# The opening of a state-space stage: input copies, turned matrices and loads in another order

**Trace summary.** How to read it: one execution, slowest core, us unless ns; L and a number is a source line. 1 busy time by engine, 2 the same in 40 slices (tenths; PEclk the granted TensorE clock), 3 DMA queues, 4 the chain that set the end, 5 groups by cost and what they waited for, 6 DMA issues and landing times. The chain is left out here.

```text
span 3911.8 us, 66237 instructions
## 1 busy us (share of the span) xinstructions
PE 3693.7 (94%) x19155; PEld 3056.3 (78%) x19156; DVE 2286.2 (58%) x4791; ACT 1213.9 (31%) x2712; POOL 1544.7 (39%) x1253
## 2 busy tenths in 40 slices
PE   7999999999999497999994999999999999999998
PEld 6888888888888486888883878888787877888886
DVE  5656565656566583566668645453536467453673
ACT  4333333323333252222222323333232332322332
POOL 2223232323232100000001757666667677676553
PEclk9999999999999598999995999999999999999999
DMA  4000000000000113333324756564656577564664
GB/s 138 22 24 29 21 32 21 32 21 32 23 31 20 63 33 124 129 134 132 135 101 152 226 173 201 166 209 129 207 152 205 166 230 225 166 188 129 205 192 113
DMA packets 175624, 463.03 MB, mean 118 GB/s; under 512 B 18048, under 2 KB 30276, under 8 KB 175048
## 3 DMA queue, kind: packets, MB, share of 16 engines
q1 hardware_dynamic: 145176, 362.77, 27.4%
q0 software_dynamic: 30400, 99.68, 10.8%
HBM read 341.25 MB, written 121.67 MB: 118 GB/s over the span
## 5 line engine op out<-in xcount | busy, mean ns | idle before, releaser
L2128 DVE CAST w_hi<-w_raw 128x2048 fp32r<-128x2048 f32 x192 | 301.5, 1570 | 655.3 <-ACTq L2276 346.6
L2332 PE MATMUL e_bank<-w_hi,e_xT_hi 128*128 x1520 | 615.0, 405 | 42.6 <-DVE w_lo L2130 22.8
L2333 PE MATMUL e_bank<-w_lo,e_xT_hi 128*128 x1520 | 603.0, 397 | 0.0
L2334 PE MATMUL e_bank<-w_hi,e_xT_lo 128*128 x1520 | 603.0, 397 | 0.0
L2130 DVE TENSOR_TENSOR w_lo<-w_raw,w_hi 128x2048 fp32r<-128x2048 f32 x192 | 508.7, 2650 | 6.6
L810 PE MATMUL a_bank<-a_w_hi,a_xT_hi 128*128 128x512 f32 (+1 forms) x1280 | 499.5, 390 | 13.6 <-DVE a_xT_lo L583 9.9
L812 PE MATMUL a_bank<-a_w_hi,a_xT_lo 128*128 128x512 f32 (+1 forms) x1280 | 484.2, 378 | 0.0
L811 PE MATMUL a_bank<-a_w_lo,a_xT_hi 128*128 128x512 f32 (+1 forms) x1280 | 481.7, 376 | 0.0
L2332 PEld LDWEIGHTS e_bank<-w_hi,e_xT_hi 128*128 128x128 f32 x1520 | 288.5, 190 | 119.9 <-issue 57.2
L2192 POOL DMA_INDIRECT x_dram<-ys,icol x95 | 247.4, 2605 | 266.9 <-ACTq L2279 252.0
L2334 PEld LDWEIGHTS e_bank<-w_hi,e_xT_lo 128*128 128x128 f32 x1520 | 288.0, 190 | 68.3
(11 more groups left out here) (414 smaller groups left out, 6863.1 us busy)
## 6 DMA issues: line engine op xcount, KB each, us to landing
w_raw<-in_w_gate SPq DMA_DIRECT2D x64, 1024.0 KB, 5.6
w_raw<-in_w_up SPq DMA_DIRECT2D x64, 1024.0 KB, 6.2
w_raw<-in_w_down SPq DMA_DIRECT2D x64, 1024.0 KB, 5.7
a_x<-in_x SPq DMA_DIRECT2D x32, 512.0 KB, 3.7
m_x<-in_x SPq DMA_DIRECT2D x32, 512.0 KB, 4.4
x_dram<-m_x SPq DMA_DIRECT2D x32, 512.0 KB, 2.6
xn_dram<-m_xn SPq DMA_DIRECT2D x32, 512.0 KB, 2.9
w_raw<-x_dram SPq DMA_DIRECT2D x32, 512.0 KB, 5.4
```

The lines of the kernel that those rows point to most:

```text
L2128: V.tensor_copy(w_hi[:, part, :], raw[r][:]).then_inc(w_hi_ready, 1)
L2332: nc.tensor.matmul(out[:], lhs_hi[:, k, :], hi, start=k == 0, stop=False)
L2333: nc.tensor.matmul(out[:], lhs_hi[:, k, :], lo, start=False, stop=False)
L2334: ins = nc.tensor.matmul(out[:], lhs_lo[:, k, :], hi, start=False, stop=k == blocks - 1)
```

**Old kernel.**

- median of 3 runs: 3909.61 us (3907.55 to 3917.47)
- profiled execution, its own time: 3913.75 us
- its span: 3911.8 us
- TensorE, VectorE, ScalarE, GpSimd busy: 94%, 58%, 31%, 39%
- mean granted TensorE clock: 0.965
- last work before the stage's barrier: the store of `mix` is issued: 1302.03 us
- first instructions of the stage: 1305.74 us
- first transposes of the next quad: 1389.94 us
- TensorE busy, 1300 to 1320, to 1340, to 1360 us: 1.01, 2.82, 11.77 us
- granted clock in the same three: 0.50, 0.50, 0.50 (0.91 from 1360 to 1380)

**Computes.**

```python
def s5_mixer(u, a_re, a_im, b_re, b_im, c_re, c_im, d_skip, log_dt, glu_w, glu_b):
    ...
    a_bar = jnp.exp(a * dt)
    b_mat = lax.complex(b_re.astype(f32), b_im.astype(f32))
    b_bar = ((a_bar - 1.0) / a)[..., None] * b_mat
    bu = jnp.einsum('bsgh,gph->bsgp', uf.astype(jnp.complex64), b_bar)
    a_seq = jnp.broadcast_to(a_bar, bu.shape)
    _, states = lax.associative_scan(_ssm_combine, (a_seq, bu), axis=1)
    c_mat = lax.complex(c_re.astype(f32), c_im.astype(f32))
    y = jnp.einsum('bsgp,ghp->bsgh', states, c_mat).real + d_skip.astype(f32).reshape(SSM_GROUPS, SSM_GROUP) * uf
    ...
```

**Patch.** ScalarE's copies out of PSUM for the first pair of groups come ahead of that pair's 16 turned matrices, and the second pair's ahead of its own 16; the first split of `w_out` moves behind both pairs. VectorE computes the powers and the factors `cr`, `ci` before it waits for the constants. `ident`, `b1`, `b2`, `c1`, `c2` are loaded first, then `u`, then `swap`, `idt` and `dskip`, on a semaphore of their own. TensorE waits for the constants at its start, and for the coefficients only ahead of the transposes of `zz`. Later quads keep their order, except for the place of TensorE's wait for the coefficients.

```diff
@@ state_space @@
-        LOADS = [(ident, io["ident"]), (swap, io["swap"]), (idt, io["idt"]), (dskip, io["dskip"]),
-                 (b1, io["b1"]), (b2, io["b2"]), (c1, io["c1"]), (c2, io["c2"])]
+        LOADS = [(b1, io["b1"]), (b2, io["b2"]), (ident, io["ident"]), (c1, io["c1"]), (c2, io["c2"])]
+        LATER = [(swap, io["swap"]), (idt, io["idt"]), (dskip, io["dskip"])]
@@ block.sync @@
             for t in range(CT):
                 sp.dma_start(u[:, t], u_v[t]).then_inc(u_in, 16)
+            for dst, src in LATER:
+                sp.dma_start(dst[:], src).then_inc(later_in, 16)
@@ block.scalar @@
-            def turn(i):
-                for e in range(QUAD):
+            def turn(i, groups):
+                for e in groups:
                     for n in range(LEVELS):
                         nc.scalar.activation(turned[:, e * LEVELS + n, :], swap[:], ACT.Copy,
                                              scale=qi[:, n, bass.ds(i * QUAD + e, 1)]).then_inc(turned_ready, 1)
...
-            act.wait_ge(consts_in, ALL_IN)
-            act.wait_ge(levels_ready, 1)
-            turn(0)
-            split_w(0)
...
                         nc.scalar.activation(rg[e][:], B1[:, 0:2 * P].rearrange("p (k n) -> p k n", k=2), ACT.Copy)\
                             .then_inc(bank1.free, 1)
+                    if i == 0:
+                        act.wait_ge(later_in, 16 * len(LATER))
+                        act.wait_ge(levels_ready, 1)
+                        turn(0, pair)
                     for e in pair:
                         (B0, bank0), (B1, bank1), (B2, bank2), _ = banks_of(e)
                         bank2.wait_full(act, i, 0)
                         nc.scalar.activation(st[e][:, PAD:PAD + CH], B2[:, 0:CH], ACT.Copy).then_inc(bank2.free, 1)
+                if i == 0:
+                    split_w(0)
                 split_w(2 * i + 1)
@@ block.vector @@
-            dve.wait_ge(consts_in, ALL_IN)
-
-            flat = lambda a: a[:].rearrange("p g h -> p (g h)")
-            chain(V.tensor_scalar(flat(b2), flat(b2), sign[:, 0:1], None, ALU.mult))
-            chain(V.tensor_scalar(flat(c1), flat(c1), sign[:, 0:1], -1.0, ALU.mult, ALU.mult))
-            chain(V.tensor_scalar(flat(c2), flat(c2), -1.0, None, ALU.mult))
             dve.wait_ge(sin_done, 2)
...
             cmul(cr[:], ci[:], ex[:], pi[:, 1, :], t2[:, 0:G], t1[:, 0:G], en[:], en2[:])
 
+            dve.wait_ge(consts_in, ALL_IN)
+
+            flat = lambda a: a[:].rearrange("p g h -> p (g h)")
+            chain(V.tensor_scalar(flat(b2), flat(b2), sign[:, 0:1], None, ALU.mult))
+            chain(V.tensor_scalar(flat(c1), flat(c1), sign[:, 0:1], -1.0, ALU.mult, ALU.mult))
+            chain(V.tensor_scalar(flat(c2), flat(c2), -1.0, None, ALU.mult))
...
             dve.wait_ge(pads_set, QUAD + 2)
+            dve.wait_ge(later_in, 16 * len(LATER))
@@ block.tensor @@
-            pe.wait_ge(coeffs, 1)
+            pe.wait_ge(consts_in, ALL_IN)
...
                 pe.wait_ge(group_copied[e], i + 1)
-                if e == 0:
-                    pe.wait_ge(coeffs, i + 1)
                 bank0.wait_free(pe, i, second)
...
                 bank1.wait_free(pe, i, 2 * second)
+                if e == 0:
+                    pe.wait_ge(coeffs, i + 1)
                 for k in range(2):
                     ins = nc.tensor.transpose(B1[:, k * P:(k + 1) * P], zz[j][:, e, 8 * k:8 * k + 8, :], ident[:])
```

More of the change, by code:

```diff
@@ L1000, in state_space @@
         consts_in = sem("s_consts_in")
-        u_in = sem("s_u_in")
+        u_in, later_in = sem("s_u_in"), sem("s_later_in")
         y_out = sem("s_y_out")
@@ L1102, in quad @@
                     act.wait_ge(steps_ready, (i + 1) * QUAD * LEVELS)
-                    turn(i + 1)
+                    turn(i + 1, range(QUAD))
                 for e in range(QUAD):
```

**Predicted.** TensorE was taken to set the state-space stage's time, waiting for ScalarE's `rg`. First state matmuls 20.6 us earlier, less 0.5 before the level steps, gave about 20 us saved: 3890 us, between 3885 and 3897.

**After the run.** The kernel needs nearly the same time, 0.44% less.

The changed kernel takes 3898.33 us, the median of 17 runs (3888.12 to 3906.84). The kernel before, timed beside it and now also 17 times, takes 3915.77 us (3907.55 to 3922.41). The ratio is 0.9956 with a 95% interval of 0.9948 to 0.9964, which is 17 us less (14 to 20). The profiled execution took 3902.30 us, with a span of 3900.3 us and a mean granted clock of 0.966.

What follows compares the result with a forecast made beforehand.

Steps and rivals of the forecast that it cites:

- TensorE no longer waits behind ScalarE's queue: State-space stage's opening: the first pair's copies go ahead of `turn(0)` and the `w_out` split, ending TensorE's wait for `rg`.
- The inputs: Opening: GpSimd's copies of `u` at 1.46 us per group, loads perhaps 1 us earlier, second group copied at about 1325.
- the first state matmuls 20.6 us earlier: Opening of the state-space stage: first state matmuls go at about 1327.6 in place of 1348.23.
- are through before TensorE is: First pair: levels come near 1332.6, its 16 turned matrices take 4.7 us, ending before TensorE's 11.3 us at half clock.
- the prediction reckoned 0.5: Before the level steps: pair two's 16 turned matrices and the later split of `w_out` cost about 0.5 us.
- What comes after should move as a whole: Behind the first state matmuls: later work moves along and nothing behind the stage overlaps, so about 20 us reaches the end.

**Why the prediction was near on the gain and wrong about the time.**

The prediction said 3890 us, 3885 to 3897, from a kernel of 3909.6 us: about 20 us less. Measured were 3898.3 us, outside the range, and 17 us less (14 to 20). Of the 8.3 us by which the forecast missed, 6.2 lie in the base that the gain was taken off and 2.2 in the gain. The base was mis-sized, and so was what becomes of the gain behind the opening; the wait that the change takes away was named rightly.

**The main cause of the gain is that TensorE no longer waits behind ScalarE's queue, and it was foretold.** The stage works on groups in quads, and each quad in two pairs. Before, TensorE had its first transposes done and then stood 18.12 us for ScalarE's copy `rg`, which was queued behind 32 turned matrices (9.45 us) that in turn waited for VectorE's levels. With ScalarE's order changed alone the first quad was 17.43 us shorter; with the loads, VectorE's order and TensorE's waits changed alone it was 4.05 us shorter; together they make 21.48 us, and the whole change has 21.39 us (84.20 to 62.81). A second execution of each kernel gives 21.44 us. The second part pays because VectorE's levels stay on the chain: ScalarE's first turned matrix comes at 27.0 us into the stage in place of 31.1.

**The range failed first by its base.** It was built on three runs with a median of 3909.61 us, which themselves spanned 10 us. Over 17 runs the kernel before has a median of 3915.77 us. A range of 12 us left no room for that. Against the base of 17 runs the same forecast of 19.6 us less would have been 3896.2 us.

**The inputs came earlier than the prediction had it.** The prediction had the first state matmuls 20.6 us earlier; they came 22.67 us earlier, at 19.8 us into the stage in place of 42.5. It had put about 0.8 us for ScalarE's copies between the second group's transposes and the first state matmuls. In the trace there is nothing between them: the first group's copies are made from 1329.22 on, and the second group's transposes run from 1329.55 to the first state matmuls at 1330.88. Those transposes also took 1.3 us and not 1.8, and the rest of the 2.1 us is that GpSimd's copies of `u` came earlier by more than reckoned.

**The step that the first pair's turned matrices "are through before TensorE is" failed, and cost little.** They ended at 1342.81, TensorE's part at 1341.97, because TensorE had started sooner; the second pair's transposes then waited 0.61 us for a block `tg` that VectorE adds up behind the matrices made from ScalarE's. The clock also rose 17.1 us after the first state matmuls, where it had been 15.3. From the first states to the next quad 1.3 us of the 22.67 were given back, where the prediction reckoned 0.5. So the 21.39 us of the trace are near the 20.1 us forecast partly by luck, as 2.1 us too few in one term and 0.8 us too few in the other work against each other.

When the clock happened to rise early, TensorE was done with the first pair 7.06 us after its start and waited 5.09 us: the first quad was then 62.42 us long, only 0.39 us shorter. A faster TensorE would win little there. Even in that execution VectorE had the second pair's matrices ready only at 1350.06, 0.9 us before TensorE reached the levels at 1350.98.

**The step "What comes after should move as a whole" failed in the profiled execution.** Behind the first quad nothing is changed but the place of one wait, yet the granted clock fell to the half (1.2 GHz) in the second quad, 4.8 us after its first transposes, and stayed down about 10 us with TensorE at work throughout; that quad took 41.90 us in place of 37.29. So 21.39 less 4.61 gives the 16.78 us by which the stage was shorter. A second execution of the same changed kernel had no fall, and its stage took 175.34 us in place of 180.34, 21.45 us under a second execution of the kernel before. The fall is therefore not a fixed part of the change. The Trainium skill, "TensorE: Matmul & The Clock Gate", Part 1: The HAM clock gate, has the point at which the clock changes vary between runs of one kernel, because the gate's timing doesn't restart with the kernel, and puts it at half a microsecond either way. The traces agree that it varies, but by far more: the clock of the changed kernel rose 17 us after the first state matmuls in one execution and 3 us in the other.

**What took the gain from 21.4 to 17 us in the timed runs is still open.** Their interval, 14 to 20, leaves out 21.4. By falls of the clock alone it would take nearly one in each execution of the changed kernel (4.0 us missing, 4.6 us each, an estimate from these rows). Falls were seen at the seams, where one quad follows another: of the three profiles that have ScalarE's new order and no matmuls added to fill TensorE's idle time, two had one fall each at one of three seams; of the four with the old order, one of them with TensorE kept at work in the first quad, none had one. Seven executions are too few to say that the new order brings the falls. Filling the seam with small matmuls cost more than a fall would return, and one execution of it without a fall decides nothing. A second possible cause is that the kernel before is quicker in some executions because its clock rises early there; all three profiles of kernels with ScalarE's old order and no filling had the rise 14 to 15 us after the first state matmuls, which speaks against it and doesn't exclude it. With TensorE kept at work through the first quad of the kernel before the median was 5.95 us lower (1 to 9), where the trace had 7.12 us; that fits a late rise as the rule, but the interval is too wide to tell. A third is the rest of the kernel, which the change doesn't touch: in the eight profiles it took between 3710.4 and 3720.0 us, and the two of the changed kernel, 3720.0 and 3719.8, are the longest. The spread of the runs goes with the clock: of the 17 of the changed kernel the three quickest had a mean granted clock of 0.969 to 0.970, the three slowest 0.964 to 0.966.

**What to carry to other kernels.**

When an engine works through its program in order, look at what stands in its queue ahead of the one result that the bottleneck waits for; here two reorderings worth 17.4 and 4.1 us added up, because each shortened a different stretch of the same chain. Count such a gain from the opening of its stage and not from the span's start, where unchanged work differed by 5 us between two executions, and put a base of three runs into the range with its own spread. A gain in one stretch says nothing of the clock afterwards: look for a stretch at 0.50 in the work behind it before calling the rest unchanged.

**What was not expected of the hardware.**

- The granted clock fell with TensorE busy: in the profiled execution of the changed kernel it was 0.50 from about 1378.7 to 1388.9, though TensorE had worked 28.74 of the 30 us ahead of it. From 1373.87 on it had run transposes for 1.8 us, waited 0.82 us, and run other matmuls for 2.2 us. The same instructions with the same wait stand at the seams of the executions that had no fall. With ScalarE's order changed alone the clock fell once in the last quad, 4.8 us after that quad's first transposes, the same distance as here. Each fall cost 4.6 us.
- TensorE's clock rose 3 us after the first state matmuls in two executions and 14 to 17 us after them in four, with the same matmuls running. In each it had stood 22 to 26 us ahead of the stage's first transposes; in three of the four it stood another 17 to 18 us behind them. The profiled execution of the changed kernel, with the rise after 17 us, didn't have that second pause, and TensorE was busy 16.39 of the 17 us from 1330 to 1347 at 0.50.
- Small float32 matmuls are dearer than I had reckoned: 14 of them with 128 columns, which the trace shows as 28 instructions, took 3.29 us at the full clock.
- GpSimd's copy of one group's inputs took 1.47 us in the opening (5.88 us for four) and 0.61 us later. The Trainium skill, "GPSIMD Engine Reference", 1. Specifications, says that GpSimd shares its SBUF interfaces with VectorE and contends, among others, with VectorE's instructions of two SBUF inputs. The trace agrees so far as VectorE was working on `zz` and `oo` from two inputs during the slow copies (1326.71 to 1332.59). A later copy of the same size also took 1.36 us; it started at 1353.34, beside VectorE's split of `w_out` (1353.01 to 1354.23), which has two inputs too. The copy of 0.61 us at 1351.78 had no VectorE instruction beside it. No run here was made to tell this apart.

```profile
1326.71 5.88 POOL L1058 COPY ug<-u_sb 128x512 f32 x4 [14.66 <-DMA u_sb<-u_dram]
1351.78 0.61 POOL L1058 COPY ug<-u_sb 128x512 f32 x1 [19.19 <-DVE tg L1225]
```
